# More places for prefetched weight blocks, earlier norm rows, and all low parts on VectorE, in a two-block transformer kernel

## What was changed

- Places for the own blocks: 31 instead of 26. One of the new ones is free early (`early9`, where the `xbc` buffers were), one is the other half of `X`, one is free after the correlations (`behind_b`) and two after the masks (`behind_skip`). The order of the places is new, and six instead of five own blocks follow the ninth `xbc` block.
- The buffers for raw `xbc` tiles (`XB`) are four instead of eight. ScalarE waits for the taps of the pair four tiles back at every second tile, and VectorE makes the first pair's taps ahead of the steps of `dt`, the others two tiles apart.
- GpSimd makes no low parts; VectorE makes all of them.
- GpSimd fetches `gain_row` and `fin_g` (the two norm rows) and makes `rep_of` right behind the masks, not behind the group norm. The keys are counted on a semaphore of their own, so that the scores wait for the keys alone. `XR` still waits for the norm rows.
- The copy of the own rows into `XQ` runs at tile 3.

```diff
 XB_ORDER = tuple(range(D_SSD // P, D_SSD // P + SSD_G)) + X_SLOTS
-PAIR_AT = (4, 5, 6, 8, 10)
-XB_HELD = 8
-OWN_FETCHES = {8: 5, 9: 1, 10: 2, 11: 3, 12: 3, 13: 2, 14: 2}
+PAIR_AT = (4, 6, 8, 10)
+XB_HELD = 4
+OWN_FETCHES = {8: 6, 9: 1, 10: 2, 11: 3, 12: 3, 13: 2, 14: 2}
...
-        XB = at("XB", [P, XB_HELD, 3 + TM], 8768)
+        XB = at("XB", [P, XB_HELD, 3 + TM], 13152)
         YO = at("YO", [P, GW], 17568)
...
         count_up = at("count_up", [P, CANDS], 21792)
-        early = [at(f"early{n}", [P, BLK], o) for n, o in enumerate([22080 + 4096 * n for n in range(7)] + [115744, 126976])]
+        early = [at(f"early{n}", [P, BLK], o) for n, o in enumerate([22080 + 4096 * n for n in range(7)] + [115744, 126976, 8768])]
         normed = [at(f"normed{n}", [P, BLK], 63520 + 4096 * n) for n in range(4)]
+        behind_b = at("behind_b", [P, BLK], 92960)
+        behind_skip = [at(f"behind_skip{n}", [P, BLK], 106528 + 4096 * n) for n in range(2)]
         own_g = at("own_g", [P, KT, SIDE], 50752)
...
         SCO = at("SCO", [P, LISTS, KEYS], 0)
-        gain_row = at("gain_row", [P, D], 8768)
+        gain_row = at("gain_row", [P, D], 2304)
         XR = at("XR", [P, D], 12864)
...
         keys = at("keys", [P, 16, KEYS], 0, base=xh_at)
-        rep_of = at("rep_of", [P, QUADS, P], 8192, base=xh_at)
+        rep_of = at("rep_of", [P, QUADS, P], 6400)
         fin_y = at("fin_y", [P, QW], 10240, base=xh_at)
...
         QT = at("QT", [P, 16, OWN], 14336, base=xh_at)
-        XQ = at("XQ", [P, QW], 0, base=x_at)
-        fin_g = at("fin_g", [P, QW], 1024, base=x_at)
+        XQ = at("XQ", [P, QW], 0, base=choice_at)
+        fin_g = at("fin_g", [P, QW], 1024, base=choice_at)
         query_g = at("query_g", [P, KT, OWN], 2048, base=x_at)
...
         landed = [sem(f"landed{s}") for s in range(SLOTS)]
-        split_hi, split_lo, split_pool = sem("split_hi"), sem("split_lo"), sem("split_pool")
+        split_hi, split_lo = sem("split_hi"), sem("split_lo")
         w_used = sem("w_used")
...
         EARLY = len(early)
-        FROM_RAW, FROM_SPLIT = EARLY + 5, EARLY + 5 + SLOTS
+        FROM_RAW, FROM_SPLIT, FROM_B, FROM_SKIP = EARLY + 6, EARLY + 6 + SLOTS, EARLY + 6 + 3 * SLOTS, EARLY + 7 + 3 * SLOTS
         own_place = [(early[n][:, :], s, had) for n, (s, had) in enumerate((
             (x_in[0], 16), (x_in[1], 16), (gain_in, 16), (mem_in, 16), (par_in, 16), (f_ln, 1), (thin_hi, 1), (thin_lo, 1),
-            (conv_done, 1)))]
-        own_place += [(X[:, 1, :], ln_xc, 1)]
+            (conv_done, 1), (row_in, 16)))]
+        own_place += [(X[:, 1, :], ln_xc, 1), (X[:, 0, :], ln_silu, CT)]
         own_place += [(normed[n][:, :], s, had) for n, (s, had) in enumerate(((f_z, 2), (ln_sum, 2), (conv_first, 4), (meta_in, 16)))]
...
             (ln_sq, 1), (ln_var, 1), (ln_rstd, 1), (ln_y, 1), (rowg_in, 48), (line_hi, 1), (line_lo, 1), (eps_in, 1)))]
-        own_turn_of = tuple(range(14)) + tuple(range(14)) + tuple(range(10)) + (11, 12, 13) + (14, 15, 16, 17)\
-            + (18, 22, 19, 23, 20, 24, 21, 25) + (0, 1, 2, 3, 4, 5, 6)
+        own_place += [(behind_b[:, :], ln_hi, CT)]
+        own_place += [(behind_skip[n][:, :], s, 4) for n, s in enumerate((ln_lo, norm_turned))]
+        own_turn_of = tuple(range(16)) + (0, 1, 2, 3, 4, 5, 6, 11, 7, 8, 9, 10, 13, 14, 15)\
+            + (0, 1, 16, 2, 3, 17, 4, 5, 28, 18, 6, 11, 19, 29, 30, 7, 8, 20, 24, 9, 10, 21, 25, 22, 26, 23, 27, 0, 1)
         assert len(own_turn_of) == len(OWN_BLOCKS)
...
-        POOL_EARLY, POOL_TILES = (7, 11, 15, 19, 23, 27, 31, 35), tuple(C0 - n for n in (9, 5, 1))
-        POOL_LOWS = POOL_EARLY + POOL_TILES
-
         def split_parts(b):
...
-            if b in POOL_LOWS:
-                return split_pool, POOL_LOWS.index(b) + 1
-            return split_lo, b + 1 - sum(n < b for n in POOL_LOWS)
+            return split_lo, b + 1
...
                     sp.wait_ge(*low_part(C0 - SLOTS + own_turn_of[w] - FROM_RAW))
+                elif own_turn_of[w] >= FROM_SKIP:
+                    sp.wait_ge(mm_done, SRC)
+                elif own_turn_of[w] >= FROM_B:
+                    sp.wait_ge(cb_prod, 1)
                 elif own_turn_of[w] >= FROM_SPLIT:
...
                 act.wait_ge(w_used, STREAM["xbc"] + j + 1)
-                if j >= XB_HELD and j % 4 == 0:
-                    act.wait_ge(xconv, 3 * (j - 4))
+                if j >= XB_HELD and j % 2 == 0:
+                    act.wait_ge(xconv, 3 * (j - XB_HELD) + 6)
                 nc.scalar.copy(XB[:, j % XB_HELD, 3:], AO[:, e % 2, 0:TM])
...
                 nc.scalar.copy(own_rows_n[:, :], Y[:, 1, 512:]).then_inc(own_kept, 1)
+
+            def residual_kept():
+
                 act.wait_ge(own_rows, 1)
...
                 if j == 3:
+                    residual_kept()
                     steps_exp()
...
                 b = b0 + j + SLOTS * i
-                if b in POOL_LOWS:
-                    return
                 dve.wait_ge(split_hi, b + 1)
...
+            def tap(j, w, seen):
+
+                k, s = XB_ORDER[j], x_slot(j)
+                o = COL["ssd_w"] + 4 * k + w
+                if seen:
+                    dve.wait_ge(xconv, seen)
+                nc.vector.scalar_tensor_tensor(out=XS[:, s, :], in0=XB[:, j % XB_HELD, w:w + TM], scalar=colp[:, o:o + 1],
+                                               in1=XS[:, s, :], op0=ALU.mult, op1=ALU.add).then_inc(xconv, 1)
+
+            def pair_taps(i):
+
+                dve.wait_ge(a_free, A_BASE["xbc"] + 2 * i + 2)
+                for w in range(3):
+                    for j in range(2):
+                        tap(2 * i + j, w, 6 * i + 2 * w + j - 1 if w else None)
+
             dve.wait_ge(dt_prod, 1)
...
             split(STREAM["xbc"] + 4, 3)
+            pair_taps(0)
             dve.wait_ge(dt_ln, 2)
...
                     .then_inc(dt_a, 1)
-
-            def tap(j, w, seen):
-
-                k, s = XB_ORDER[j], x_slot(j)
-                o = COL["ssd_w"] + 4 * k + w
-                if seen:
-                    dve.wait_ge(xconv, seen)
-                nc.vector.scalar_tensor_tensor(out=XS[:, s, :], in0=XB[:, j % XB_HELD, w:w + TM], scalar=colp[:, o:o + 1],
-                                               in1=XS[:, s, :], op0=ALU.mult, op1=ALU.add).then_inc(xconv, 1)
-
-            def pair_taps(i):
-
-                dve.wait_ge(a_free, A_BASE["xbc"] + 2 * i + 2)
-                for w in range(3):
-                    for j in range(2):
-                        tap(2 * i + j, w, 6 * i + 2 * w + j - 1 if w else None)
...
                 if j in PAIR_AT:
-                    pair_taps(PAIR_AT.index(j))
+                    pair_taps(PAIR_AT.index(j) + 1)
             masked()
...
             dve.wait_ge(own_rstd, 1)
-            dve.wait_ge(late_rows, 96)
+            dve.wait_ge(late_rows, 80)
             nc.vector.scalar_tensor_tensor(out=XR[:, :], in0=Y[:, 0, :], scalar=stat[:, OWN_RSTD + 1:OWN_RSTD + 2],
...
-            def split(b):
-
-                pool.wait_ge(split_hi, b + 1)
-                high, low = split_parts(b)
-                nc.gpsimd.tensor_tensor(low, weights(b)[0], high.bitcast(F32), ALU.subtract).then_inc(split_pool, 1)
-
             pool.wait_ge(tile_ss, 2)
...
             nc.gpsimd.tensor_tensor(wl[:, 1, :], raw[:, 1, :], wh[:, 1, :].bitcast(F32), ALU.subtract).then_inc(split_lo, 1)
-            for b in POOL_EARLY[:2]:
-                split(b)
             for k in range(TT):
...
                 inverse_root(stat[:, 8 + k:9 + k], stat[:, k:k + 1], D, norm_rstd)
-            split(POOL_EARLY[2])
-
             pool.wait_ge(picked, 6)
...
-            for b in POOL_EARLY[3:]:
-                split(b)
             pool.wait_ge(consts, 8)
...
-            split(POOL_TILES[0])
-
             pool.wait_ge(dt_a, 2)
...
-            split(POOL_TILES[1])
-
             for c in range(SRC):
...
                     .then_inc(skip_done, 1)
-            split(POOL_TILES[2])
-
-            def group_root(side):
-
-                r = side_rows(side)
-                pool.wait_ge(grp_ss, side + 1)
-                inverse_root(stat[r, GRP_RSTD:GRP_RSTD + 1], stat[r, GRP_SS:GRP_SS + 1], GW, grp_rstd, r.start)
-
-            group_root(0)
-            pool.wait_ge(w_used, C0)
-            pool.dma_start(keys[:, :, :], keys_in).then_inc(late_rows, 16)
+            pool.dma_start(gain_row[:, :], post_gains[3].partition_broadcast(P)).then_inc(late_rows, 16)
+            for q in range(QUADS):
+                pool.dma_start(fin_g[quarter(q), :], post_gains[4][QW * q:QW * q + QW].partition_broadcast(OWN))\
+                    .then_inc(late_rows, 16)
             pool.wait_ge(peer_consts, 2)
...
                                     ALU.mult).then_inc(peer_consts, 1)
+
+            def group_root(side):
+
+                r = side_rows(side)
+                pool.wait_ge(grp_ss, side + 1)
```

(22 more changed lines are left out.)

## The computation

```python
def first_block(x, mem, ...):
    h = rms_norm(x, norm_mix_pre)                      # conv over 31 positions + attention with forget gates, then w_out
    x = x + rms_norm(hybrid_mixer(h, ...), norm_mix_post)
    x = x + rms_norm(memory_cross_attention(rms_norm(x, norm_mem_pre), rms_norm(mem, norm_memkv), ...), norm_mem_post)
    return x + rms_norm(squared_relu_mlp(rms_norm(x, norm_mlp_pre), w_up, w_down), norm_mlp_post)

def second_block(x, meta_tokens, ...):
    h = concat([meta, x])                              # 16 + 256 positions
    h = h + hybrid_mixer_2(rmsnorm(h, g_mix), ...)     # SSD scan (24 heads) beside a short convolution, then w_out
    h = h + peer_ffn(rmsnorm(h, g_ffn), w_q, sub_keys, expert_u, expert_v)
    return rmsnorm(h, g_final)[:, 16:]

def peer_ffn(n, w_q, sub_keys, expert_u, expert_v):
    q = (n @ w_q).reshape(T, 8, 2, 128)                # 8 heads, two halves
    s = einsum('thsd,hskd->thsk', q, sub_keys)         # scores against 128 keys for each half
    # top 16 of each half, top 16 of their sums: 128 of 16,384 experts for each token
    act = gelu(einsum('td,tkd->tk', n, expert_u[experts])) * softmax(best)
    return einsum('tk,tkd->td', act, expert_v[experts])
```

## Where the time went without the edit

| | |
|---|---|
| median, lowest, highest of 3 runs | 615.61, 615.55, 628.39 us |
| profiled execution, its span | 615.1, 613.1 us |
| busy: TensorE, VectorE, ScalarE, GpSimd | 524.2, 410.7, 300.1, 102.8 us |
| low parts on VectorE (L1176) | x112, 142.2 us busy, mean 1,274 ns |
| low parts on GpSimd (L1953) | x11, 27.9 us busy, mean 2,540 ns |
| convolution taps on VectorE (L1312) | x120, 59.4 us busy, mean 548 ns |
| DMA, GB/s in the eleven slices of 15.3 us from 429 to 598 us | 279 168 257 311 344 336 326 336 339 340 335 |
| DMA, mean over the span | 225 GB/s, 137.7 MB |

### Its profile

How to read it: one execution, slowest core, us unless ns; L and a number is a source line. 1 busy time by engine, 2 the same in 40 slices (tenths; PEclk the granted TensorE clock), 3 DMA queues, 4 the chain that set the end, 5 groups by cost and what they waited for, 6 DMA issues and landing times.

```text
span 613.1 us, 9660 instructions; the slowest of 8 cores (609.2 to 613.1 us)
## 1 busy us (share of the span) xinstructions
PE 524.2 (86%) x3745; PEld 416.5 (68%) x3745; DVE 410.7 (67%) x834; ACT 300.1 (49%) x568; POOL 102.8 (17%) x103
## 2 busy tenths in 40 slices
PE   6998999999999999999999999999999853333333
PEld 5988988788988888888888887886798541000000
DVE  3799899957869766766666668345495165945443
ACT  5669467667977545454544458354644112200001
POOL 2231120112000002200000000052211243243320
PEclk8999999999999999999999999999999995555555
DMA  7784562235422767777765661999848999999993
GB/s 226 248 264 160 173 219 104 86 122 171 138 104 88 241 218 238 219 247 243 237 229 181 177 202 37 291 306 330 279 168 257 311 344 336 326 336 339 340 335 111
DMA packets 33712, 137.68 MB, mean 225 GB/s; under 512 B 4004, under 2 KB 4532, under 8 KB 29572
## 3 DMA queue, kind: packets, MB, share of 16 engines
q1 hardware_dynamic: 28082, 101.71, 52.1%
q0 software_dynamic: 5376, 35.28, 17.0%
q10 hardware_dynamic: 210, 0.09, 0.1%
HBM read 136.92 MB, written 0.13 MB: 224 GB/s over the span
## 4 chain that ended last, share of the span: by engine, by line
PE 60%; DVE 15%; DMA 15%; ACT 3%; issue 2%; POOL 2%; DVEq 0%; POOLq 0%; ACTq 0%
PE AO L2072 27%; PE Y L2072 27%; DMA held<-in_experts,expert 8%; DVE CV L1312 7%; DVE wl L1176 4%; DMA held<-in_experts,last_rows 3%; PE M L2072 3%; DMA fin_g<-in_post 2%; DMA X<-in_x 1%; DMA raw<-in_stream 1%; POOL held L2055 1%; DVE equal_j L1786 1%; ACT wh L658 1%; PE M L2164 1%; PE M L2517 0%
## 5 line engine op out<-in xcount | busy, mean ns | idle before, releaser
L2072 PE MATMUL AO<-xhl,wh 128*128 128x256 f32 (+2 forms) x832 | 202.6, 323 | 2.1 <-ACT QK L744 0.8
L1176 DVE TENSOR_TENSOR wl<-raw,wh 128x1024 fp32r<-128x1024 f32 x112 | 142.2, 1274 | 56.2 <-ACT wh L658 55.5
L2072 PEld LDWEIGHTS AO<-xhl,wh 128*128 128x128 f32 x832 | 139.0, 191 | 16.2 <-issue 4.5
L658 ACT CAST wh<-raw 128x1024 fp32r<-128x1024 f32 x123 | 128.8, 1053 | 42.2 <-PE Y L2072 40.4
L2072 PE MATMUL AO<-xhl,wl 128*128 128x256 f32 (+1 forms) x544 | 149.4, 284 | 0.0
L2072 PEld LDWEIGHTS AO<-xhl,wl 128*128 128x128 f32 x544 | 103.2, 190 | 2.8
L2072 PE MATMUL Y<-held,spread 128*32 128x256 f32 x256 | 34.5, 634 | 60.1 <-DVE spread L1879 60.1
L2072 PEld LDWEIGHTS Y<-held,spread 128*32 128x32 f32 x256 | 6.5, 140 | 87.8 <-DVE spread L1879 87.8
L1870 DVE CUSTOM_DVE_ANT_0 dot_junk<-held,XR 128x1024 f32<-128x1024 f32 x32 | 39.2, 1226 | 34.9 <-DMA held<-in_experts,expert 33.6
L1312 DVE SCALAR_TENSOR_TENSOR CV<-UP,colp,CV 128x256 f32<-128x256 f32 x120 | 59.4, 548 | 1.2 <-ACT CV L763 0.9
L1953 POOL TENSOR_TENSOR wl<-raw,wh 128x1024 fp32r<-128x1024 f32 x11 | 27.9, 2540 | 150.1 <-ACT wh L658 150.1
(11 more groups left out here) (377 smaller groups left out, 820.1 us busy)
## 6 DMA issues: line engine op xcount, KB each, us to landing
raw<-in_stream SPq DMA_DIRECT2D x128, 512.0 KB, 4.5
early<-in_stream SPq DMA_DIRECT2D x34, 512.0 KB, 7.0
normed<-in_stream SPq DMA_DIRECT2D x11, 512.0 KB, 9.0
wide_raw<-in_stream SPq DMA_DIRECT2D x8, 512.0 KB, 17.5
rowg<-in_post SPq DMA_DIRECT2D x3, 512.0 KB, 5.1
X<-in_stream SPq DMA_DIRECT2D x3, 512.0 KB, 7.8
X<-in_x SPq DMA_DIRECT2D x2, 512.0 KB, 7.9
memx<-in_mem SPq DMA_DIRECT2D x1, 1024.0 KB
```

The lines of the kernel that those rows point to most:

```text
L658: nc.scalar.copy(split_parts(b)[0], place).then_inc(split_hi, 1)
L1176: nc.vector.tensor_tensor(low, weights(b)[0], high.bitcast(F32), ALU.subtract).then_inc(split_lo, 1)
L2072: return nc.tensor.matmul(o, a, b, start=start, stop=stop)
```

## Expected

It took VectorE and TensorE as nearly full in the opening and DMA as having little room at the end; 1.5 + 2.0 + 0.9 = 4.4 us gave 611.2 us, 8 times in 10 between 606.5 and 615.2.

## On the chip

The kernel now needs 0.61% less time.

The kernel takes 612.08 us after the change (median of 6 runs, 611.44 to 613.38); the ratio to the kernel before is 0.9939, with a 95% interval of 0.992 to 0.9958. That is 3.8 us less than the 615.84 us of the kernel before in the same measurement, within 2%. Executions in which a die was granted a lower clock and took longer (628.39 us, say) are left out; on the chip of the first four experiments cores 0 to 3 were granted at most 0.88 in every run, so there the mean of cores 4 to 7 is compared. The profiled execution has cores between 604.4 and 611.2 us.

What follows compares the result with a forecast made beforehand.

Steps and rivals of the forecast that it cites:

- GpSimd's low parts hold VectorE: Opening: VectorE stands still beside GpSimd's low parts, losing about 2.2 us each; handing over six saves VectorE some 5 us.
- The opening's term: First 120 us: TensorE, almost full with 9.1 us to give back, gains only 1.5 us from VectorE making the low parts.
- No cost in the `xbc` stage: `xbc` stage: no time counted; only the opening and the end were said to react.
- the smaller ring of four buffers: `xbc` stage, way to a slower kernel: late ScalarE casts stall TensorE half a microsecond in most of 16 tiles; near 622 us.
- The backlog of DMA at the end: From 475 us to the end: about 3 us of queued weight blocks and rows can move to 430 to 470 us; gain 2 us.
- The wait for the final norm row: At the scores, before the first expert fetch: their 0.87 us wait for the final norm row goes, counted as 0.9 us.

Runs made afterwards that it cites:

- the first four experiments: Low parts on VectorE alone, against kernel before: 611.9 us; against kernel after: eleven low parts back on GpSimd 611.3, only the last back 609.3, useless GpSimd work 618.3.

## Afterwards

### Why the prediction came out right in time, and which of its steps missed

The forecast was 611.2 us, within 2% of before; the measured median is 612.08, a gain of 3.8 us where 4.4 were forecast. That the sum came out so close is in part luck: by stages the opening gave 1.3 us more than counted (2.8 for 1.5), the end 0.9 less (2.0 for 2.9), and a stage that was put at nothing lost 1.1.

**Main cause.** The gain is the sum of two gains at two ends, less a loss between them (means of eight cores, one profiled execution of each kernel). In the opening, GpSimd's low parts no longer hold VectorE up: its 120 taps fell from 59.4 to 50.5 us, and the sums over the convolution start 2.8 us earlier. At the end, the weight blocks are in their places before the first expert fetch: from the issue of the keys, behind the last `xbc` tile, to the end it takes 138.2 us instead of 140.2. Against these stands a loss of 1.1 us in the `xbc` stage. Either part has its gain without the other: with the low parts moved alone the kernel gained 1.1 us and took 140.2 us from the keys to the end, as before; with places, buffers and norm rows alone it gained 1.7 us and took 138.1 there. Both together gave 4.6 us in the mean of the cores on another chip; why that is more than the sum of 2.8 is open.

**GpSimd's low parts hold VectorE: right, shown.** Two taps that started beside such a part took 3.02 us, and 1.00 us after the change. Work for GpSimd that nobody needs, put at the same eight moments while VectorE made all these low parts, stretched four taps from 1.67 to 3.17 and 3.96 us and moved the sums over the convolution to 126.6 us. So the hold comes from GpSimd's work itself, not from low parts that are ready late. The Trainium skill states it in "SBUF — State Buffer" (Who interferes with whom): "A DVE instruction with two SBUF inputs contends with a GpSimd instruction that reads SBUF". The traces agree (3.02 us for two taps beside GpSimd's low part, 1.00 without): a tap and a low part have two inputs in SBUF, and so have both kinds of GpSimd work.

**The opening's term: right in kind, too small.** The prediction counted 1.5 us of TensorE's 9.1 us of gaps in the first 120. Most of these gaps stayed: in the mean of the cores 5.5 of 9.2 us lie ahead of the first product with split weights (in high and low parts), at 13.8 us, before the change and after it. Behind it TensorE was idle for 3.75 us before and 2.05 after, so 1.7 us of gaps closed. The whole stretch from that product to the sums fell from 104.9 to 102.4 us; the other 0.8 us stands in rows in which TensorE counts as busy (101.2 and 100.4 us), and where it comes from is open. The last 0.3 us of the 2.8 lies ahead of the stretch. That the gaps lie where VectorE is late was tested on another chip: they were 2.3 us with the early low parts on GpSimd, 0.1 to 0.2 with these on VectorE, and 9.4 with the useless work added. Over one execution each, the sums start at 119.0 us in the two kernels with early low parts on GpSimd and at 116.5 in the five executions with these on VectorE (the useless work left out).

**No cost in the `xbc` stage: wrong, the step that missed.** The prediction took the three late low parts as free on VectorE, and named the smaller ring of four buffers only as the way to a slower kernel. The stage grew from 84.1 to 85.2 us on every core. VectorE now waits 3.50 us for the high part of the last block before it begins the masks; taps and SiLU come late, and TensorE waits 1.3 us for them. With this one low part back on GpSimd and the four buffers kept, the stage took 84.15 us; with the low parts moved alone and eight buffers it took 85.2. So the order did it, not the ring.

**The backlog of DMA at the end: right in kind, 1.5 us instead of 2.0.** This is the stretch from the first expert fetch to the end, 115.2 us before and 113.8 after. DMA from 430 to 470 us rose from 0.72 to 0.97 busy, and from 485 to 505 us it fell from 1.01 to 0.41 (0.40 to 0.59 over all cores), so little of the backlog is left for more places to move. That the early norm rows have a share in this is hardly so: with their fetches put back behind the group norm the ratio was 0.9937, that of the whole change, and the time from the keys to the end 138.3 us.

**The wait for the final norm row: 0.5 us instead of 0.9.** This is the stretch from the keys to the first expert fetch, 25.0 us before and 24.5 after. The wait is gone, but the scores then wait 0.36 us for the copy of the query. It went because the keys have a semaphore of their own; it stayed gone with late norm rows. With the low parts moved alone, without places or semaphore, it was 0 to 3.68 us on the four cores compared, and what it cost came back behind the first fetch.

What stays open: the opening varies by several us between cores and executions, so its share is known only to about 1 us. Which of the five places, their order and the keys' semaphore makes how much of the 2.0 us at the end was not taken apart. And with the last low part back on GpSimd the `xbc` stage was short again, but the kernel gained 3.7 us on its chip where the whole change gave 4.4 on the same cores of another, so that the time falls with the stage is not shown.

### What to carry to other kernels

Before work is given to GpSimd because "it is idle", look at VectorE's instructions that start beside it: two taps of 3.02 us beside one of 1.00 say that the helper costs more than it takes over (1.22 us for a low part on VectorE), and then VectorE makes the part itself. When an instruction is moved to an engine that has time on average, look at what stands behind it in that engine's order: one low part of 1.2 us ahead of the masks made its stage 1.1 us longer, because its wait moved with it. And a wait that grows at one mark is not yet a loss: with the low parts moved alone the way to the first expert fetch grew by 1.2 us and the way behind it shrank by as much, so add up the stages between two marks that no part of the change moves against each other.

### What the runs showed of the hardware that was not expected

The useless GpSimd instructions of 384 columns took 1.33 us each (28.0 us for the first 21 on one core), 3.5 ns for a column, where the low parts of 1,024 columns took 2.5 ns for a column (2,540 ns). That GpSimd is held up by VectorE's instructions as well would explain it; no run took that apart. And the mean way from the first expert fetch to the end was 113.4 to 114.3 us in all seven executions with the places or with the low parts moved, against 115.2 before. That would credit the low parts with a gain at the end; counted from the issue of the keys, on the cores compared, it is 140.2 us in the two kernels without the new places and 137.8 to 138.3 in the six executions with them.
